# Mixer scores as three products of split queries and keys, transposes moved ahead of the head product

### What is the reference?

```python
# mixer 0, for each chunk of queries
s = jnp.einsum('bqhd,bkhd->bhqk', q_c, k_c, preferred_element_type=jnp.float32) * scale + bias
s = jnp.where(valid[None, None, None, :], s, -jnp.inf)
p = jax.nn.softmax(s, axis=-1).astype(v_c.dtype)
out = jnp.einsum('bhqk,bkhd->bqhd', p, v_c)
# mixer 1, for each block of 128 queries
z = jnp.einsum('bqhd,bkhd->bhqk', q_b, k_b, preferred_element_type=jnp.float32) * scale
log_beta = jnp.where(causal, jax.nn.log_sigmoid(z), -jnp.inf)
log_1m_beta = jnp.where(causal, jax.nn.log_sigmoid(-z), 0.0)
stick = lax.cumsum(log_1m_beta, axis=log_1m_beta.ndim - 1, reverse=True) - log_1m_beta
a = jnp.exp(log_beta + stick).astype(v_b.dtype)
out = jnp.einsum('bhqk,bkhd->bqhd', a, v_b)
```

### What was edited?

The sum of the two halves of queries and keys now goes back into `both`. ScalarE copies it to `qk_hi` in float32r, and VectorE subtracts that into `qk_lo`. The scores are three accumulated products, high by high, high by low and low by high, with a second wait, for the low part, ahead of the second product. There is one buffer for each part in place of two of `qkT`. In the loop over pairs, `turn_probs` of this pair goes ahead of `head_out` of the pair before and of the next pair's scores; only the last pair's stays at the end.

```diff
-        qkT = [in_hT(0, f"qkT{p}", [P, 2, SEQ]) for p in range(2)]
+        qk_hi = in_hT(0, "qk_hi", [P, 2, SEQ], F32R)
+        qk_lo = in_hT(0, "qk_lo", [P, 2, SEQ], F32R)
...
             def scores(m, pp):
 
-                pe.wait_ge(qk_ready, m * PAIRS + pp + 1)
+                pe.wait_ge(qk_hi_done, m * PAIRS + pp + 1)
...
-                q, k = qkT[pp % 2][:, 0, :], qkT[pp % 2][:, 1, :]
                 for r, (a, b) in reversed(list(enumerate(SPANS))):
-                    for h in range(2):
-                        part = slice(h * HD, (h + 1) * HD)
-                        last = pe.matmul(SCORES[pp % 2][:, h, a:b], q[part, r * P:(r + 1) * P], k[part, 0:b - a],
-                                         start=True, stop=True)
+                    for i, (q, k) in enumerate(((qk_hi, qk_hi), (qk_hi, qk_lo), (qk_lo, qk_hi))):
+                        if i == 1 and r == 1:
+                            pe.wait_ge(qk_lo_done, m * PAIRS + pp + 1)
+                        for h in range(2):
+                            part = slice(h * HD, (h + 1) * HD)
+                            last = pe.matmul(SCORES[pp % 2][:, h, a:b], q[part, 0, r * P:(r + 1) * P],
+                                             k[part, 1, 0:b - a], start=i == 0, stop=i == 2)
                 last.then_inc(scores_done, 1)
...
                     for todo in FILL[pp]:
                         fill(m, todo)
+                    if pp + 1 < PAIRS:
+                        turn_probs(m, pp)
                     if pp > 0:
                         head_out(m, pp - 1)
                     if pp + 1 < PAIRS:
                         scores(m, pp + 1)
-                    turn_probs(m, pp)
+                turn_probs(m, PAIRS - 1)
...
             def qk_copy(m, pp):
...
-                    act.wait_ge(qk_ready, m * PAIRS + pp)
+                    act.wait_ge(qk_lo_done, m * PAIRS + pp)
                 act.activation(both[:], QK[:, :, SEQ:], ACT.Copy).then_inc(qk_copied, 1)
+
+            def qk_hi_part(m, pp):
+
+                act.wait_ge(qk_summed, m * PAIRS + pp + 1)
+                if pp > 0:
+                    act.wait_ge(scores_done, m * PAIRS + pp)
+                act.activation(qk_hi[:], both[:], ACT.Copy).then_inc(qk_hi_done, 1)
...
             def qk_add(m, pp):
 
                 dve.wait_ge(qk_copied, m * PAIRS + pp + 1)
-                if pp >= 2:
-                    dve.wait_ge(scores_done, m * PAIRS + pp - 1)
-                dve.tensor_tensor(qkT[pp % 2][:], QK[:, :, 0:SEQ], both[:], ALU.add).then_inc(qk_ready, 1)
+                dve.tensor_tensor(both[:], QK[:, :, 0:SEQ], both[:], ALU.add).then_inc(qk_summed, 1)
+
+            def qk_lo_part(m, pp):
+
+                dve.wait_ge(qk_hi_done, m * PAIRS + pp + 1)
+                dve.tensor_tensor(qk_lo[:], both[:], qk_hi[:], ALU.subtract).then_inc(qk_lo_done, 1)
```

More of the change, by code:

```diff
@@ L143, in build, with in_hT @@
         room = [hT_at + KF * SEQ * 4, hT_at + 2 * KF * SEQ * 4]
-        def in_hT(which, name, shape):
+        def in_hT(which, name, shape, dt=F32):
             size = 4 * shape[1] * shape[2]
@@ L148, in in_hT @@
             assert place[which] <= room[which]
-            return nc.alloc_sbuf_tensor_at(name, shape, F32, offset=place[which] - size)
+            return nc.alloc_sbuf_tensor_at(name, shape, dt, offset=place[which] - size)
         first = nc.alloc_sbuf_tensor_at("first", [P, KD * FIRST_ROW], F32, offset=room[1] - 4 * KD * FIRST_ROW)
-        qkT = [in_hT(0, f"qkT{p}", [P, 2, SEQ]) for p in range(2)]
+        qk_hi = in_hT(0, "qk_hi", [P, 2, SEQ], F32R)
+        qk_lo = in_hT(0, "qk_lo", [P, 2, SEQ], F32R)
         v = in_hT(0, "v", [P, ROWS, D])
@@ L219, in build @@
         v_done, v_copied = sem("v_done"), sem("v_copied")
-        qk_copied, qk_ready = sem("qk_copied"), sem("qk_ready")
+        qk_copied, qk_summed = sem("qk_copied"), sem("qk_summed")
+        qk_hi_done, qk_lo_done = sem("qk_hi_done"), sem("qk_lo_done")
         scores_done = sem("scores_done")
@@ L552, in qk_block @@
                 if pp > 0:
-                    pe.wait_ge(qk_ready, m * PAIRS + pp)
+                    pe.wait_ge(qk_summed, m * PAIRS + pp)
                 for k in range(KD):
@@ L838, in mixer_scalar @@
                 qk_copy(m, 0)
+                qk_hi_part(m, 0)
                 hi_unit(n0 + 6)
@@ L849, in mixer_scalar @@
                         qk_copy(m, pp + 1)
+                        qk_hi_part(m, pp + 1)
                     if HI_LATE[pp]:
@@ L1134, in mixer_vector @@
                 qk_add(m, 0)
+                qk_lo_part(m, 0)
                 lo_unit(n0 + 6)
@@ L1146, in mixer_vector @@
                         qk_add(m, pp + 1)
+                        qk_lo_part(m, pp + 1)
                         if LO_LATE[pp]:
```

### Where does the old version spend its time?

The page is one execution under the profiler, slowest core; times in us unless marked ns, Lnnn a source line. Parts: engine busy times, 40 slices in busy tenths (PEclk is TensorE's granted clock), DMA queues, the critical chain, the costliest instruction groups (busy, mean ns, idle before and its releaser), DMA issues.

```text
span 972.8 us, 13384 instructions
## 1 busy us (share of the span) xinstructions
PE 963.9 (99%) x5202; PEld 815.3 (84%) x5202; DVE 645.9 (66%) x775; ACT 488.4 (50%) x611; POOL 41.5 (4%) x71
## 2 busy tenths in 40 slices
PE   9999999999999999999999999999999999999997
PEld 8888888888878888888888888888888788888886
DVE  6766673776668666664676666648777777666635
ACT  6555553266663555562245555443655445555530
POOL 0200000001001000000000000001111100000000
PEclk9999999999999999999999999999999999999999
DMA  9965566475452655556555555753744445555611
GB/s 356 324 200 178 193 212 228 145 261 174 142 188 99 232 177 199 186 190 243 173 185 194 183 185 200 250 181 124 261 139 160 144 150 196 183 201 178 228 75 43
DMA packets 51692, 183.91 MB, mean 189 GB/s; under 512 B 5920, under 2 KB 6720, under 8 KB 51648
## 3 DMA queue, kind: packets, MB, share of 16 engines
q1 hardware_dynamic: 48944, 175.00, 52.8%
q0 software_dynamic: 2560, 8.18, 2.6%
q10 hardware_dynamic: 144, 0.13, 0.0%
HBM read 182.21 MB, written 1.07 MB: 188 GB/s over the span
## 4 chain that ended last, share of the span: by engine, by line
PE 96%; DVE 1%; DMA 1%; issue 1%; SPq 0%; ACT 0%; POOLq 0%; POOL 0%; DVEq 0%
PE psum L404 30%; PE psum L408 15%; PE psum L353 12%; PE psum L355 12%; PE psum L354 12%; PE psum L556 6%; PE psum L559 3%; PE psum L596 1%; PE psum L606 1%; PE psum L341 1%; PE psum L618 1%; DMA raw<-in_units 1%; DVE w_lo L894 0%; PE psum L619 0%; SPq L296 0%
## 5 line engine op out<-in xcount | busy, mean ns | idle before, releaser
L885 DVE TENSOR_TENSOR w_lo<-raw,w_hi 128x2048 fp32r<-128x2048 f32 x160 | 364.9, 2293 | 192.1 <-ACT w_hi L683 191.8
L404 PE MATMUL psum<-xT,w_hi 128*128 128x512 f32 x1280 | 402.4, 396 | 0.5 <-DVE w_lo L894 0.4
L683 ACT ACTIVATE w_hi<-raw 128x2048 fp32r<-128x2048 f32 x160 | 303.3, 1907 | 89.9 <-PE psum L355 89.9
L408 PEld LDWEIGHTS psum<-xT,w_lo 128*128 128x128 f32 x1280 | 240.4, 188 | 56.8
L408 PE MATMUL psum<-xT,w_lo 128*128 128x256 f32 x1280 | 251.5, 278 | 0.0
L404 PEld LDWEIGHTS psum<-xT,w_hi 128*128 128x128 f32 x1280 | 195.1, 189 | 1.1 <-DVE w_lo L894 0.9
L353 PE MATMUL psum<-w_hi,hT_hi 128*128 128x512 f32 (+1 forms) x422 | 164.3, 389 | 0.0
L354 PE MATMUL psum<-w_lo,hT_hi 128*128 128x512 f32 (+1 forms) x422 | 163.0, 386 | 0.0
L355 PE MATMUL psum<-w_hi,hT_lo 128*128 128x512 f32 (+1 forms) x422 | 163.0, 386 | 0.0
L726 ACT ACTIVATE hT_hi<-hiddenT 128x256 f32 (+1 forms) x82 | 34.2, 418 | 200.1 <-DVE hiddenT L914 200.1
L355 PEld LDWEIGHTS psum<-w_hi,hT_lo 128*128 128x128 f32 x422 | 79.3, 188 | 16.1
(11 more groups left out here) (87 smaller groups left out, 658.3 us busy)
## 6 DMA issues: line engine op xcount, KB each, us to landing
raw<-in_units SPq DMA_DIRECT2D x324, 512.0 KB, 4.7
gain<-in_ln_g POOLq DMA_DIRECT2D x6, 512.0 KB, 3.9
shift<-in_ln_b POOLq DMA_DIRECT2D x6, 512.0 KB, 5.2
first<-in_first SPq DMA_DIRECT2D x7, 384.0 KB, 6.2
x<-in_x SPq DMA_DIRECT2D x1, 1024.0 KB, 16.8
rel<-bias_by_distance POOLq DMA_DIRECT2D x8, 128.0 KB, 4.2
rel<-bias_by_distance POOLq DMA_DIRECT2D x8, 96.0 KB, 4.0
out<-x SPq DMA_DIRECT2D x2, 256.0 KB, 2.0
```

The costliest lines, as they stand in the source:

```text
L404: pe.matmul(TILE[j][:, which, :], as_gu(w_hi[s])[:, k, at:at + P], xT[:, kk, :, :], start=kk == 0, stop=False)
L408: last = pe.matmul(TILE[j][:, which, 0:SEQ], as_gu(w_lo[s])[:, k, at:at + P], xT[:, kk, 0, :], start=False, stop=kk == KD - 1)
L683: act.activation(w_hi[slot][:], raw[raw_slot][:], ACT.Copy).then_inc(hi_done, 1)
L885: dve.tensor_tensor(w_lo[slot][:], raw[raw_slot][:], w_hi[slot][:], ALU.subtract).then_inc(lo_done, 1)
```

### What were the times without the change?

| | |
|---|---|
| median of three runs | 974.71 us |
| the profiled execution, own time | 974.53 us |
| the profiled execution, span | 972.8 us |
| TensorE (PE) busy | 963.9 us, 99% |
| VectorE (DVE) busy | 645.9 us, 66% |
| ScalarE (ACT) busy | 488.4 us, 50% |
| chain that ended last: PE | 96% |
| chain that ended last: PE at L596, the scores | 1% |
| granted TensorE clock | 0.998 of full speed |

### What happened to the run time?

Change in run time: +0.77%.

The changed kernel takes 982.53 us (median of four runs, 981.56 to 982.96) against 974.75 us for the kernel before (four runs): a ratio of 1.0077, 95% interval 1.0065 to 1.0089. It is 7.8 us slower.

What follows compares the result with a forecast made beforehand. TensorE was taken to bound the kernel, almost never idle in the mixers too. Sum: 974.7 + 0 (products) + 2 (added latency) + 1 (second wait) = 977.7 us, range 971.5 to 983.

Steps and rivals of the forecast that it cites:

- 4 us of its width either way: Scores: twelve single-pass products for eight two-pass records, uncertain by 0.25 us a pair either way, 4 us over 16 pairs.
- No change from the products: Scores on TensorE: fewer columns, up to 0.2 us a pair, set against four more weight loads; counted as 0.
- Transposes ahead of the head product hide some 0.6 us: TensorE, before the scores: doing the six transposes first hides some 0.6 us of the added copy and subtraction.
- just in time: Pair with its sum ready 0.75 us before use: with the transposes first, the low parts come just in time.
- I take 1 us a mixer, 2 us in all: Added latency before the scores, in an early pair, the first pair and those carrying two weight units: 2 us lost.
- an early pair: Pair whose sum ended at 218.80 us and scores began at 218.85 us: estimated to lose 0.5 us to added latency.
- 0.1 us on half of the pairs, 1 us: Second wait inside the scores keeps weight loads from running ahead: some 0.1 us on half of the pairs, 1 us.

### Why the forecast had the direction right and the size too small

The forecast was 977.7 us with a range of 971.5 to 983, slower likelier than not; the kernel took 982.53 us. The time lies just inside the range, but the loss is 7.8 us where 3 us were forecast. That the range held is in part luck: 4 us of its width either way were meant for the products, which cost nothing. Pairs of heads are counted from 0 below, and a quiet pair is one in which TensorE does not wait for the new parts.

**The main cause.** Between the sum of queries and keys and the scores stand two new steps, a copy on ScalarE (0.63 us) and a subtraction on VectorE (0.69 us), 1.38 us with the passing from engine to engine. Where the sum ends 1.5 us after the projection (the products that make the pair's queries and keys), TensorE's other work hides the chain, and the low part is ready 0.27 us ahead of its first product. Where weight units stand in the same queues, the sum ends 2 to 4 us after it, and TensorE stands; it also stands in the second pair of each mixer, which has no head product to fill the time. Nine of the 16 pairs hold 7.1 us of loss. With five weight units of each mixer cut to an eighth in ScalarE's and VectorE's queues, the changed kernel took 976.69 us, while the same cut in the kernel before left it at 974.79 us: apart from the second pair of each mixer, which together kept 1.25 us, the chain shows only behind those units.

**No change from the products.** The forecast put the twelve single-pass products at the price of the eight records of the four-pass form. That held: with the products alone, on one tensor in float32r, the kernel took 974.75 us against 974.82 us, and a pair's scores 0.84 us against 0.85 us. The section "TensorE Precision Notes" of "FP8 and Floating Point Precision" in the Trainium skill gives true float32 as four passes through the array. Three passes for four would be a quarter less by that count; the trace shows 1% less.

**Transposes ahead of the head product hide some 0.6 us.** This held, and carries more than the forecast gave it. In a quiet pair the scores begin 2.96 us after the projection, where they began 2.27 us after it, 0.7 us later. With the transposes put back and the split kept, the kernel took 987.81 us, and all 16 pairs waited for the low part. In the quiet pairs the low part was forecast to come just in time; it came 0.27 us early.

**"I take 1 us a mixer, 2 us in all" for the pairs in which TensorE stands for the new parts.** This is the step that failed, in size and not in kind: they took 3.9 us and 3.2 us. The forecast looked at an early pair, took 0.5 us for it, and spread that over two or three pairs of a mixer, with the sums ending when they had ended before. Two things were missed.

First, the sums do not stay where they were. ScalarE takes its work in order, and the copy of the high part stands in its queue right behind the copy of the products, so it waits there for VectorE's sum: 19.7 us over the kernel. The next weight unit waits behind it, then VectorE's half of that unit, then the softmax behind that, then the next sum. In mixer 0 the sum of pair 1 came 2.08 us after the projection instead of 1.53 us, that of pair 5 4.04 us instead of 2.68 us. With the high part made on VectorE instead, both were back at 1.53 and 2.66 us, and the kernel took 979.01 us; 1.2 of the 3.5 us gained lie in six pairs that gained only what the chain is shorter there, 0.2 us each. The sum of pair 2 did not come back (2.60 us, 1.93 us before). The trace shows that VectorE's own round from the sum of pair 1 to that of pair 2 grew too, with the two steps in its queue or waited for there: from 9.11 to 10.45 us in the changed kernel, and to 10.24 us with the high part on VectorE. The section "Engine vs sequencer instructions" of "PSUM — Partial Sum Buffer" in the Trainium skill says that the queues of ScalarE and VectorE are strictly first in, first out. The trace agrees: the weight unit of pair 0 starts at 211.31 us, right behind the high part's copy, 2.5 us after the copy of the products began, where it had started 0.5 us after it. ScalarE in pair 0 of mixer 0, before:

```profile
208.12 0.60 ACT L796 ACTIVATE both<-psum 128x512 f32<-128x512 f32 x1 [1.35 <-PE psum L559]
208.62 1.91 ACT L683 ACTIVATE w_hi<-raw 128x2048 fp32r<-128x2048 f32 x1
```

and after:

```profile
208.77 0.60 ACT L802 ACTIVATE both<-psum 128x512 f32<-128x512 f32 x1 [1.35 <-PE psum L561]
210.78 0.63 ACT L809 ACTIVATE qk_hi<-both 128x512 fp32r<-128x512 f32 x1 [1.40 <-DVE both L1135]
211.31 1.90 ACT L689 ACTIVATE w_hi<-raw 128x2048 fp32r<-128x2048 f32 x1
```

Second, where the sum is late, TensorE waits twice, once for each part, and a second wait in the middle of the scores makes their 0.84 us into 1.44 us. Taking only the second wait away, with all three products on the high part, gave 980.03 us, 2.5 us back and not 5: in pairs 1 and 2 of mixer 0 TensorE waited longer for the high part and the pairs kept their length, 9.91 and 10.44 us, since VectorE and ScalarE set it.

**"0.1 us on half of the pairs, 1 us" for the second wait where it does not stand.** Too much: a quiet pair lost 0.03 to 0.05 us in all.

A hint of the size lay in the trace before: the sums of pairs 0, 2, 5 and 6 of mixer 0 ended 1.9 to 2.7 us after the projection, and only the other four at 1.5 us. The forecast worked from two pairs of the 1.5 us kind, and took the late ones in with a round figure. It was no more than a hint: after the change pair 6 of mixer 0 stayed quiet, and pair 1, whose sum had ended at 1.5 us, lost most.

### What carries over to other kernels?

A step that is put between two engines costs its latency only where the slack is used up, so the slack has to be read for every round of a loop, not for one: here the low part came 0.27 us early in quiet rounds, and the others lost up to 1.17 us. An operation that waits for another engine should not stand in an in-order queue ahead of work that is already due; the wait is then handed to everything behind it. And a count of passes alone is no forecast of TensorE's time: here three passes in twelve records took 0.84 us, and four in eight records 0.85 us.

### What was not expected of the hardware?

Twelve products of 64 rows and 256 or 128 columns, each with its own weight load, ran at 0.07 us apiece (0.84 us for twelve), and eight records of the four-pass form at 0.11 us apiece (0.85 us for eight). The section "Key Properties" of "TensorEngine Tiling (Array Packing)" in the Trainium skill says that different tiles can load weights and multiply at the same time. The trace fits that: the records of the two heads overlap, their starts lying within 0.02 us of each other, but the shorter products did not make the pair shorter.

A stand of TensorE is not its idle time in the profile. In a pair with a wait for the low part the scores took 0.60 us longer from start to start, while the row of the matmuls gives 0.34 us of idle and that of the weight loads 0.54 us: of the 0.60 us, 0.50 us lie ahead of the second product, partly under the modelled end of the first, and 0.10 us behind it. The waits listed for the matmuls of the scores come to 4.2 us and those for their weight loads to 8.5 us; the pairs lost 7.1 us, so neither sum is the loss.

One stand came with a lower clock. In the profiled execution of the kernel with the split and the transposes put back (988.71 us), TensorE had no matmul running for 1.23 us ahead of the scores of pair 1 of mixer 0, and again for 0.34 us inside them. The granted clock was 0.50 of full speed, the level of 1.2 GHz, from 221.8 to 225.0 us, and the pair took 11.60 us where it took 9.91 us with the transposes ahead. In the other three executions of that kernel the mean granted clock was 0.998, and 0.996 in this one; the median of 987.81 us lies between two of those three.

On VectorE the copy of 128x512 from float32 to float32r took 0.43 us, on ScalarE 0.63 us.
